# Moving the weight casts among the stages of an eight-core hybrid decoder

## What was changed

The 21 later casts are dealt out otherwise: before, two beside up and two beside down of each of units 0 to 4 and one beside up of unit 5; after, five beside up and three beside down of unit 0, three beside down and none beside up of units 1 to 4, and one beside up of unit 5. The order of the pieces stays. `merge(a, b)` puts the k-th of n items of b behind the first k/n of a, so the last of them stands at the end of the stage.

```diff
             if u < 6:
 
-                first = self.merge(first, [("cast",)] * (2 if u < 5 else 1))
-                second = self.merge(second, [("cast",)] * (2 if u < 5 else 0))
+                first = self.merge(first, [("cast",)] * (5, 0, 0, 0, 0, 1)[u])
+                second = self.merge(second, [("cast",)] * (3 if u < 5 else 0))
```

## The computation

```python
def sqrelu_mlp(x, w_up, w_down):                      # w_up (1024, 4096), w_down (4096, 1024)
    return jnp.square(jax.nn.relu(x @ w_up)) @ w_down
...
for layer in range(DEPTH):
    hn = rmsnorm(x, norm_mix[layer])
    if layer < N_A_LAYERS:
        y, hr, hi = s5_mixer(hn, ...)                 # S5 scan, gelu, y @ w_glu, gate
    else:
        q = rmsnorm((hn @ w_q[b]).reshape(...), q_norm[b])
        o = banded_prompt_attention(q, k_all, v_all, attn_sinks[b])
        y = o.reshape(...) @ w_o[b]
    x = x + y
    x = x + sqrelu_mlp(rmsnorm(x, norm_ffn[layer]), w_up[layer], w_down[layer])
    if layer == N_A_LAYERS - 1:
        k_sh, v_sh = shared_kv(x, kv_norm, w_kv, k_norm)
```

## The kernel as it stood

| | us |
|---|---|
| three timed executions | 3050.8, 3059.41, 3438.86 |
| median | 3059.41 |
| the profiled execution | 3047.7 |
| its span, slowest core (3) | 3046.1 |
| spans of the eight cores | 2998.7 to 3046.1 |
| mean granted TensorE clock of the cores | 0.967 to 0.972 |
| PE busy on core 3 | 2795.3 (92%) |
| POOL busy on core 3 | 1032.9 (34%) |

### Profiler output for the unedited kernel

The page is one execution under the profiler, slowest core; times in us unless marked ns, Lnnn a source line. Parts: engine busy times, 40 slices in busy tenths (PEclk is TensorE's granted clock), DMA queues, the critical chain, the costliest instruction groups (busy, mean ns, idle before and its releaser), DMA issues.

```text
span 3046.1 us, 48825 instructions; the slowest of 8 cores (2998.7 to 3046.1 us)
## 1 busy us (share of the span) xinstructions
PE 2795.3 (92%) x16771; PEld 1411.7 (46%) x16771; DVE 1261.1 (41%) x2186; ACT 1110.4 (36%) x2108; POOL 1032.9 (34%) x1196
## 2 busy tenths in 40 slices
PE   4576899799999989999999899999999999999999
PEld 3564344344444445444444444444444444444453
DVE  6884355343333535220343444444334443543301
ACT  5433532433225222313252543526253434434120
POOL 3432554536345352515140321304040403215040
PEclk9687999999999999999999999999999999999899
DMA  8999688779598886846544435445354545355234
GB/s 167 160 140 196 160 229 234 203 229 240 165 239 211 238 225 197 220 155 198 191 166 165 167 139 177 155 144 191 139 189 144 187 145 185 126 166 132 97 126 142
DMA packets 153598, 539.10 MB, mean 177 GB/s; under 512 B 17580, under 2 KB 75340, under 8 KB 111180
## 3 DMA queue, kind: packets, MB, share of 16 engines
q1 hardware_dynamic: 101484, 490.61, 49.9%
q0 software_dynamic: 51152, 45.09, 12.9%
q10 hardware_dynamic: 720, 0.26, 0.0%
HBM read 531.65 MB, written 96.14 MB: 206 GB/s over the span
## 4 chain that ended last, share of the span: by engine, by line
PE 78%; DMA 9%; DVE 6%; issue 3%; ACT 2%; POOL 1%; SPq 1%; DVEq 0%; ACTq 0%; POOLq 0%
PE bank L1394 27%; PE bank L1384 25%; PE bank L1404 5%; PE bank L1415 5%; DMA W<-wup 4%; PE bank L1425 4%; DMA xst<-xp 2%; DMA trb<-sTr 2%; PE bank L1375 1%; PE bank L1453 1%; PE bank L2349 1%; PE bank L1465 1%; DMA Ya<-y 1%; DVE Gs L1786 1%; PE bank L1296 1%
## 5 line engine op out<-in xcount | busy, mean ns | idle before, releaser
L1384 PE MATMUL bank<-XT,W 128*128 128x512 bf16 x4096 | 946.3, 383 | 54.0 <-DMA W<-wup 26.7
L1394 PE MATMUL bank<-W,Hh 128*128 128x512 bf16 x4096 | 938.6, 382 | 1.5 <-DMA W<-wdn 1.5
L2031 POOL TENSOR_TENSOR Hh<-Hh 128x512 bf16<-128x512 bf16 x512 | 550.0, 1078 | 701.8 <-ACT Hh L1637 700.6
L1384 PEld LDWEIGHTS bank<-XT,W 128*128 128x128 bf16 x4096 | 386.0, 98 | 497.8 <-issue 93.7
L1394 PEld LDWEIGHTS bank<-W,Hh 128*128 128x128 bf16 x4096 | 389.5, 98 | 449.4 <-issue 29.6
L1637 ACT ACTIVATE Hh<-bank 128x512 bf16<-128x512 f32 x512 | 305.5, 598 | 618.4 <-PE bank L1384 615.6
L1905 DVE TENSOR_TENSOR scf<-bank,bias 128x512 f32<-128x512 f32 x248 | 160.5, 686 | 353.7 <-PE bank L1453 350.6
L1404 PE MATMUL bank<-W,XTg 128*128 128x512 bf16 x1024 | 230.6, 387 | 8.5 <-DVE du L1850 4.0
L1702 ACT ACTIVATE exb<-scf 128x512 bf16<-128x512 f32 x248 | 151.2, 626 | 232.2 <-DVE scf L1905 168.9
L1955 POOL TENSOR_SCALAR rstd<-ssq 128x1 f32<-128x1 f32 x96 | 25.7, 267 | 519.0 <-ACT HNt L1620 513.9
L1404 PEld LDWEIGHTS bank<-W,XTg 128*128 128x128 bf16 x1024 | 100.8, 99 | 135.4 <-issue 22.8
(11 more groups left out here) (376 smaller groups left out, 3037.5 us busy)
## 6 DMA issues: line engine op xcount, KB each, us to landing
W<-wup SPq DMA_DIRECT2D x128, 1024.0 KB, 6.8
W<-wdn SPq DMA_DIRECT2D x128, 1024.0 KB, 5.3
W<-wglu SPq DMA_DIRECT2D x28, 1024.0 KB, 7.3
W<-wkvq SPq DMA_DIRECT2D x24, 1024.0 KB, 5.0
wyb<-sWy SPq DMA_DIRECT2D x48, 384.0 KB, 10.4
wup<-w_up POOLq DMA_DIRECT2D x16, 1024.0 KB, 48.0
wdn<-w_down POOLq DMA_DIRECT2D x16, 1024.0 KB, 62.7
R<-xp SPq DMA_DIRECT2D x8, 2048.0 KB, 22.0
```

Source lines behind the costliest of these rows:

```text
L1384: ins = e.matmul(m.banks[b][:, 0:512], lhsT=W[:, kt, (ft % 4) * 128:(ft % 4 + 1) * 128], rhs=m.XT[:, kt, :], start=(kt == 0), stop=(kt == 7))
L1394: ins = e.matmul(m.banks[b][:, 0:512], lhsT=m.Hh[:, ft, r * 128:(r + 1) * 128], rhs=W[:, f, :], start=(ft == 0), stop=(ft == 31))
L2031: e.tensor_tensor(out=m.Hh[:, ft, :], in0=m.Hh[:, ft, :], in1=m.Hh[:, ft, :], op=ALU.mult).then_inc(*S["squared"].up((l, u, ft)))
```

## Forecast, written ahead of the run

TensorE was taken to bound the kernel, busy 92% of the span. The terms, 8 - 14 + 2 = -4 us on executions of 3048 to 3059 us, gave 3049 us, between 3032 and 3070; within 2% had chance 0.96.

## Timing with the edit

Slower: a run takes 1.2% more time than it did.

| | before | after |
|---|---|---|
| median of five executions, us | 3050.8 | 3088.08 |
| lowest | 3038.34 | 3082.42 |
| ratio of the executions, 95% interval | | 1.0122 (1.0096 to 1.0149) |
| the profiled execution | 3047.7 | 3082.42 |
| mean span of the eight cores in it | 3022.9 | 3060.9 |

The kernel is 1.2% slower, about 37 us. The slowest core is now core 6. Page of after, part 3, the queue of the casts (packets, MB, share of the 16 engines) is to the last digit what the earlier trace rows shows, so no byte was added.

A forecast was written before the change was run, and what follows sets the result against it.

The forecast's parts named there:

- TensorE bounds the kernel: Whole kernel: TensorE is busy 92% of the span, and layer 0's stages are lengthened only where it waits.
- the casts act through the loads that share the DMA engines: Layer 0: the change removes no work and can only change how long loads sharing the DMA engines take.
- the size of the loss in unit 0: Up and down of unit 0: four more casts make the DMA all but saturated, an estimated loss of 8 us.
- The balance: Unit 0: four more casts take 38 us of the engines, against 38 us free in its up and down stages.
- the tables act on TensorE through VectorE: Unit 0: the S5 tables feed VectorE, which TensorE follows; part of the 8 us estimated loss there.
- weight tiles as what could bear twice their time: Unit 0: a weight tile may take about twice its time before TensorE misses it.
- slow side: Unit 0: eight casts saturate the DMA, tables and rows come late, the clock falls; costs 25 us, giving 3074 us.
- The gain in the up stages of units 1 to 4: Up of units 1 to 4, each losing two casts: 10 us of waits and 4 us of clock gained.
- the up stage with no cast at its middle: Up of unit 5, only cast at its end: 70 us against 73, so most of the wait stays.
- The loss in the down stages: Down of units 1 to 4: the stages have room and lose 2 us in all to a third cast.
- The stage picked as a sample: Down of unit 2: a DMA share of 0.60, given as showing that the down stages have room.

The follow-up runs named there:

- the run with the eight casts repeated: Against the kernel before: five casts beside up and three beside down of unit 0, units 1 to 3 two and two, one beside up of unit 4; ratio 1.0063.

## Review

### Why the prediction was wrong

It forecast 3049 us, 4 us less than before, within 3032 to 3070. The kernel takes 3088 us, 1.22% more than before (1.0096 to 1.0149).

The main cause: eight casts beside unit 0 instead of four make the loads of its S5 tables (operands of 192 to 384 KB, fetched shortly before their use) land late, and with that its two stages 29 us longer on the mean of the cores (66.3 to 80.0 and 71.3 to 86.9 us), out of 38 us for the whole kernel. With the eight beside unit 0 and the next three units as before, those two stages were 31 and 30 us longer in two profiles, and the kernel took 1.0063 of the time before (1.0039 to 1.0087); the later units, left with fewer casts, gave some 8 us back in it. With the new dealing from unit 1 on alone it took 1.0032 (1.0009 to 1.0054). With eight DMAs in unit 0, four of them an eighth of the size, it took 0.9979 (0.9958 to 1.0001). So it is the bytes and packets of the casts, not their issue on GpSimd.

Point by point:

- That TensorE bounds the kernel, and that the casts act through the loads that share the DMA engines, held. Nobody waits for a later piece in the changed kernel either: all behind up of unit 5 took 1761.8 us in both.
- **The step that failed is the size of the loss in unit 0.** The prediction had four more casts of at most 9.6 us each, 38 us of the engines, against 38 us that they had free, and took 8 us for what would not fit. It measured 29. The balance itself was too kind: its 38 us free were counted from 345 us, and 10 of them lie in the 12 us ahead of the first relu of unit 0, where the DMA share was 0.16. Between the stage's own marks (357, 425 and 499) the shares were 0.78 and 0.84, which leaves 27 us free; the queue of the casts took 32 us more of the engines than before. And a balance of capacity says only whether the stage could hold the traffic; it does not say how late a load lands while the engines are that full. At a DMA share of 0.92 and 0.93 the 256 KB S5 table took 17.4 us instead of 6.7, VectorE waited 54.8 us for it instead of 17.3, and TensorE, in its fixed order, was idle for 31 us of these stages instead of 11.
- The prediction let the tables act on TensorE through VectorE. In down that is so, with 11.2 us. In up TensorE's longest wait, 8.8 us, was for a table of its own, the 192 KB operand of the S5 matmul, and another 5.6 us came by way of VectorE and ScalarE.
- The prediction did name the S5 tables as what would come late, and weight tiles as what could bear twice their time. Both are so: the 1 MB tiles landed in 10.7 us instead of 7.0 (up) and in 16.6 instead of 8.6 (down), and TensorE waited for none of them in unit 0. The Trainium skill, page "DMA: Bandwidth & Descriptors", section "Queues, rings and completion order", says that each DMA engine goes round robin between the queues it has work for, a packet at a time. By that rule a small load on SyncE's queue shares the engines with the queue of the casts as long as a cast is under way, and the trace agrees, with 12.5 us for the 192 KB table instead of 6.2; it does not show the order of the packets. The tables also stand in one queue with the weight tiles, and how much of their lateness is waiting behind a slower tile is open.
- Its slow side was this very mechanism, saturated DMA, late tables and a clock that falls behind the waits. It put 25 us on top of the forecast for it, which made 3074 us, outside its own range. The mechanism came, at 29 us in all for unit 0; the way on to 3088 us is what follows, in the later units. The clock fell to 0.92 and 0.90 in unit 0 of core 3, which made 6 of its 26 us; in the run with the eight casts repeated, up of unit 0 on that core was 8 us longer at a clock of 1.00.
- The gain in the up stages of units 1 to 4 was put at 14 us. It measured 5.7, and 5.1 with the later dealing alone. TensorE's waits for the weight tiles of up on core 3 went from 26.7 to only 23.9 us. The prediction had the reason at hand, as the up stage with no cast at its middle was nearly as long as those with one, and still credited 10 of the 26.7 us to the casts.
- The loss in the down stages was put at 2 us and measured 9.5, and 8.8 with the later dealing alone. The stage picked as a sample, unit 2 with a DMA share of 0.60, was the emptiest of the four; those of unit 1 and 3, with norms and S5 loads beside them, stood at 0.79 and 0.81 on core 3 before:

```profile
600.00:691.00 91.00, 79.55 (x464) 39.62 (x461) 40.07 (x61) 29.67 (x51) 30.00 (x44) 0.98 0.79 228
950.00:1042.00 92.00, 80.41 (x466) 39.85 (x464) 39.57 (x59) 29.47 (x52) 31.21 (x46) 0.98 0.81 236
```

The added time lies in just these two: down of unit 1 rose from 109.7 to 116.8 us and down of unit 3 from 105.1 to 107.3, while those of units 2 and 4 stayed within 0.2 us. How far the two sums are real is open, because stages that were dealt alike differed by 4 to 6 us between profiles; the 0.3% for both together is measured, in a kernel whose unit 5 was dealt otherwise too.

Open too: the effects of unit 0 alone (0.63%) and the later units alone (0.32%) sum to 0.95%, the change is 1.22%. The intervals allow it; no run tells whether there is an interaction.

### What to carry to other kernels

Background traffic that nobody waits for still has a price, set by the load beside it that has the least time to spare: look for the small just-in-time loads of the stage, not only for the largest stream. Do not count on filling a stage up to its free DMA share: here a fill from 0.78 and 0.84 to 0.92 and 0.93 multiplied the landing time of a 256 KB table by 2.6. The share alone does not give the price either, as an up stage of the kernel before ran at 0.96, its tables landing in 18.7 us, with TensorE busy for 67.6 of its 69 us. So read, for every stage that takes more of such work, the DMA share between the stage's own marks and who waits for its small loads, and spread the work evenly first.

### What the runs showed of the hardware

With the DMA share up from 0.78 and 0.84 to 0.92 and 0.93 in the two stages of unit 0, the table and weight loads of SyncE's queue landed later on core 3 in the median: the 256 KB table in 17.4 us instead of 6.7 (2.6 times), the 192 KB one in 12.5 instead of 6.2 (2.0), the 384 KB one in 15.0 instead of 8.2 (1.8), the 1 MB weight tiles in 10.7 instead of 7.0 (1.5) and in 16.6 instead of 8.6 (1.9). So the size of a load does not order them. Two 256 KB loads of rows (`xst`) were not slowed, with 3.9 us against 4.2. The other cores agree for the 256 KB table: 5.8 to 7.7 us before, 16.0 to 17.4 after.

The GB/s of the profile fell in both stages, from 220 to 205 and from 223 to 210, but it counts a casting DMA by the bytes that it writes, here half of those that it reads. By the bytes read it is an estimated 244 GB/s before and 251 after for the two stages together.
